# Expert matrices as one 4 MB transfer each, 32 KB per partition, in a mixture-of-experts step

### Which function is being tuned?

```python
def moe(h, w_router, b_router, w_gate, b_gate, w_up, b_up, w_down, b_down):
    ...
    top_v, top_i = lax.top_k(logits, TOP_K)
    top_w = jax.nn.softmax(top_v, axis=-1)
    comb = jnp.sum(jax.nn.one_hot(top_i, N_EXPERTS, dtype=jnp.float32) * top_w[..., None], axis=1)
    ...
    gate = jnp.einsum('td,edf->tef', t, w_gate) + b_gate
    up = jnp.einsum('td,edf->tef', t, w_up) + b_up
    gate = jnp.minimum(gate, SWIGLU_LIMIT)
    up = jnp.clip(up, -SWIGLU_LIMIT, SWIGLU_LIMIT)
    act = (up + 1.0) * gate * jax.nn.sigmoid(SWIGLU_ALPHA * gate) * comb[..., None]
    out = jnp.einsum('tef,efd->td', act, w_down) + comb @ b_down
```

### What does the change do?

The bytes that are loaded and the arithmetic stay. gate, up and the even experts' down become one transfer of 4 MB into two neighbouring slots, with one contiguous row of 32 KB to a partition; the odd experts' down, whose slots (11 and 0) don't touch, stays in two transfers of 2 MB, now with one row of 16 KB to a partition. A partition then holds eight neighbouring rows of a matrix instead of four, so the order of the contraction changes: h2 is written with its columns grouped by eight, and w_down is permuted on the host. PE waits for and releases gate and up whole; down is released by halves, and the even expert's next down waits for the second.

```diff
+    down = x['w_down'].reshape(1, NE, 4, P, 2, D).transpose(0, 1, 3, 2, 4, 5).reshape(1, NE, D, D)
...
-        HOME = ((9, 10, 6, 5, 4, 3), (7, 8, 1, 2, 0, 11))
+        HOME = (((9, 10), (5, 6), (3, 4)), ((7, 8), (1, 2), (11, 0)))
+        pairs = {a: at(f"pair{a}", RING + a * SLOT, [P, KD, D]) for a in (1, 3, 5, 7, 9)}
...
-        def half_of(w, i):
-
-            if i < 4:
-                return w.rearrange("(b p k) c -> b p (k c)", b=2, p=P)[i % 2]
-            return w.rearrange("(b q p k) c -> b p q (k c)", b=2, q=2, p=P)[i % 2]
+        def apart(turn, m):
+
+            a, b = HOME[turn][m]
+            return b != a + 1
+
+        def tile_of(turn, m, k):
+
+            a, b = HOME[turn][m]
+            return (ring[a] if k < 4 else ring[b])[:, k % 4] if apart(turn, m) else pairs[a][:, k]
+
+        def whole(w):
+
+            return w.rearrange("(p k) c -> p (k c)", k=KD)
+
+        def half(w, b):
+
+            return w.rearrange("(p b k) c -> b p (k c)", p=P, b=2)[b]
...
+            def load_matrix(w, turn, m):
+                a, b = HOME[turn][m]
+                sp.dma_start(pairs[a][:, :, :].rearrange("p k c -> p (k c)"), whole(w)).then_inc(unit_in[turn][m], 16)
+
+            def load_half(w, turn, b):
+                sp.dma_start(ring[HOME[turn][2][b]][:, :, :].rearrange("p k c -> p (k c)"), half(w, b))\
+                    .then_inc(unit_in[turn][2 + b], 16)
...
             sp.wait_ge(bank_full, first["y"] + 3)
-            for i in (0, 1, 2):
-                prefetch(0, i)
+            prefetch(0, 0)
             sp.wait_ge(sem("bias_ready"), 1)
             sp.wait_ge(bank_full, first["zT"] + 3)
-            prefetch(0, 3)
+            prefetch(0, 1)
             sp.wait_ge(sem("yc_ready"), 3)
-            for i in (4, 5):
-                prefetch(0, i)
-            for i in (0, 1):
-                prefetch(1, i)
+            prefetch(0, 2)
+            prefetch(1, 0)
...
-                        sp.wait_ge(unit_used[i], done)
-                        sp.dma_start(slot(turn, i), src).then_inc(unit_in[turn][i], 16)
+                    for m in range(2):
+                        sp.wait_ge(unit_used[m], done)
+                        load_matrix(W3[m][0, bass.ds(e, 1)].rearrange("e f c -> (e f) c"), turn, m)
+                    down = w_down[0, bass.ds(e, 1)].rearrange("e f c -> (e f) c")
+                    if turn == 0:
+                        sp.wait_ge(unit_used[3], done)
+                        load_matrix(down, turn, 2)
+                    else:
+                        for b in range(2):
+                            sp.wait_ge(unit_used[2 + b], done)
+                            load_half(down, turn, b)
...
-                    natural = lambda a: a.rearrange("p (r kk k) -> p r kk k", kk=2, k=2)
-                    pool.tensor_tensor(h2[:, tau, h].rearrange("p (kk r k) -> p r kk k", kk=2, k=2), natural(h_mid[:, h]),
-                                       natural(rb[:, 1, h]), ALU.add).then_inc(sem("h2_ready"), 1)
+                    natural = lambda a: a.rearrange("p (r kk k) -> p r kk k", kk=4, k=2)
+                    by_k = h2[:, tau, :].rearrange("p (kk r k) -> p r kk k", kk=4, k=2)[:, 64 * b_:64 * b_ + 64]
+                    pool.tensor_tensor(by_k, natural(h_mid[:, h]), natural(rb[:, 1, h]), ALU.add)\
+                        .then_inc(sem("h2_ready"), 1)
...
                     for k in range(KD):
-                        i = 2 * m + k // 4
-                        if k % 4 == 0:
-                            pe.wait_ge(unit_in[turn][i], 16 * pair + 16)
+                        if k == 0:
+                            pe.wait_ge(unit_in[turn][m], 16 * pair + 16)
...
-                        if k % 4 == 3:
-                            ins.then_inc(unit_used[i], 1)
+                    ins.then_inc(unit_used[m], 1)
...
-                    i = 4 + k // 4
-                    if k % 4 == 0:
-                        pe.wait_ge(unit_in[turn][i], 16 * pair + 16)
+                    if k == 0 or k == 4 and apart(turn, 2):
+                        pe.wait_ge(unit_in[turn][2 + k // 4], 16 * pair + 16)
...
                     if k % 4 == 3:
-                        ins.then_inc(unit_used[i], 1)
+                        ins.then_inc(unit_used[2 + k // 4], 1)
```

More of the change, by code:

```diff
@@ L47 @@
 NSLOT = 12
-UNITS_E = 6
 SCRATCH = 1024
@@ L151, in laid_out @@
             ("biases", np.tile(biases, (3, 1))), ("w_router", by_partition(x['w_router'][0], KD)),
-            ("b_router", x['b_router']), ("w_gate", x['w_gate']), ("w_up", x['w_up']), ("w_down", x['w_down']),
+            ("b_router", x['b_router']), ("w_gate", x['w_gate']), ("w_up", x['w_up']), ("w_down", down),
             ("norm_f_g", x['norm_f_g'])]
@@ L268, in build @@
         wrt = at("wrt", GA + 3584 + 224, [P, KD, NE])
-        END = RING + HOME[0][0] * SLOT
+        END = RING + HOME[0][0][0] * SLOT
         x_end = at("x_end", END, [P, 2, D])
@@ L373, in store_tokens @@
                 eng.dma_start(t[0].rearrange("(c j) d -> j c d", j=CH)[j], yo[rows, tau, :]).then_inc(sem("y_out"), 16)
-        W6 = [(w_gate, 0), (w_gate, 1), (w_up, 0), (w_up, 1), (w_down, 0), (w_down, 1)]
-        UNITS = ("g0", "g1", "u0", "u1", "d0", "d1")
+        W3 = (w_gate, w_up, w_down)
+        UNITS = ("gate", "up", "down", "down_end")
         unit_in = [[sem(f"{turn}_expert_{u}_in") for u in UNITS] for turn in ("even", "odd")]
         unit_used = [sem(f"expert_{u}_used") for u in UNITS]
-        def slot(turn, i):
-            r = ring[HOME[turn][i]][:, :, :]
-            if i < 4:
-                return r.rearrange("p k c -> p (k c)")
-            return r.rearrange("p (q k) c -> p q (k c)", q=2)
-        def half_of(w, i):
-            if i < 4:
-                return w.rearrange("(b p k) c -> b p (k c)", b=2, p=P)[i % 2]
-            return w.rearrange("(b q p k) c -> b p q (k c)", b=2, q=2, p=P)[i % 2]
+        def apart(turn, m):
[8 more added lines that the diff above has]
+            return w.rearrange("(p b k) c -> b p (k c)", p=P, b=2)[b]
         def lags(eng, g2, jj, i, n, x, m, signal):
@@ L459, in _, with prefetch @@
             load(wout[:, :, :].rearrange("p k c -> p (k c)"), w_out, "wout_in")
-            def prefetch(e, i):
-                sp.dma_start(slot(e, i), half_of(W6[i][0][0, e], i)).then_inc(unit_in[e][i], 16)
+            def prefetch(e, m):
+                load_matrix(W3[m][0, e], e, m)
+            def load_matrix(w, turn, m):
[4 more added lines that the diff above has]
+                    .then_inc(unit_in[turn][2 + b], 16)
             sp.wait_ge(sem("mod_sums"), 4)
@@ L487, in _ @@
             sp.wait_ge(bank_full, first["o3"] + 1)
-            prefetch(1, 2)
-            prefetch(1, 3)
+            prefetch(1, 1)
             sp.wait_ge(sem("x2_ready"), 4)
@@ L494, in _ @@
             sp.wait_ge(sem("h2_ready"), 4)
-            prefetch(1, 5)
-            prefetch(1, 4)
+            load_half(w_down[0, 1], 1, 0)
+            load_half(w_down[0, 1], 1, 1)
             def rounds_before(e):
@@ L926, in expert_round @@
             def expert_round(R, pair, turn):
-                def w(i):
-                    return ring[HOME[turn][i]]
                 pe.wait_ge(sem("XT_ready"), R + 1)
@@ L941, in expert_round @@
                     for k in range(KD):
-                        i = 2 * m + k // 4
-                        if k % 4 == 0:
-                            pe.wait_ge(unit_in[turn][i], 16 * pair + 16)
+                        if k == 0:
+                            pe.wait_ge(unit_in[turn][m], 16 * pair + 16)
                         for fq in range(4):
                             ins = pe.matmul(out[32 * fq:32 * fq + 32, :], XT[:, k % 2, (k // 2) * 32:(k // 2) * 32 + 32],
-                                            w(i)[:, k % 4, fq * QU:(fq + 1) * QU], start=False,
+                                            tile_of(turn, m, k)[:, fq * QU:(fq + 1) * QU], start=False,
                                             stop=(k == KD - 1), skip_group_check=True)
-                        if k % 4 == 3:
-                            ins.then_inc(unit_used[i], 1)
+                    ins.then_inc(unit_used[m], 1)
                     if m == 0:
@@ L972, in expert_round @@
                 for k in range(KD):
-                    i = 4 + k // 4
-                    if k % 4 == 0:
-                        pe.wait_ge(unit_in[turn][i], 16 * pair + 16)
+                    if k == 0 or k == 4 and apart(turn, 2):
+                        pe.wait_ge(unit_in[turn][2 + k // 4], 16 * pair + 16)
                     for dq in range(4):
                         ins = pe.matmul(pY[32 * dq:32 * dq + 32, :], actT[:, k % 2, (k // 2) * 32:(k // 2) * 32 + 32],
-                                        w(i)[:, k % 4, dq * QU:(dq + 1) * QU], start=False, stop=(k == KD - 1),
+                                        tile_of(turn, 2, k)[:, dq * QU:(dq + 1) * QU], start=False, stop=(k == KD - 1),
```

(8 more changed lines are left out.)

### Where does the old version spend its time?

The page is one execution under the profiler, slowest core; times in us unless marked ns, Lnnn a source line. Parts: engine busy times, 40 slices in busy tenths (PEclk is TensorE's granted clock), DMA queues, the critical chain, the costliest instruction groups (busy, mean ns, idle before and its releaser), DMA issues.

```text
span 1127.6 us, 32284 instructions
## 1 busy us (share of the span) xinstructions
PE 932.5 (83%) x13926; PEld 557.6 (49%) x13927; DVE 339.3 (30%) x819; ACT 240.3 (21%) x401; POOL 28.3 (3%) x29
## 2 busy tenths in 40 slices
PE   3899698799997878997878779999956999686873
PEld 1577574455553534553544445555523555353531
DVE  7899833322221111221212112222211222111213
ACT  4364722211111111111111101111100111110111
POOL 2001012000000000000000000000000000000000
PEclk8899799799998989999898989999988999998986
DMA  9738999899999999999999999999999999999996
GB/s 377 317 150 335 341 345 394 353 425 425 427 426 424 426 427 427 425 427 427 427 429 426 424 426 427 426 427 425 425 427 426 427 427 425 424 427 426 425 427 197
DMA packets 41936, 451.56 MB, mean 400 GB/s; under 512 B 4426, under 2 KB 4938, under 8 KB 6362
## 3 DMA queue, kind: packets, MB, share of 16 engines
q1 hardware_dynamic: 41162, 450.28, 96.1%
q10 hardware_dynamic: 432, 0.57, 0.2%
q0 software_dynamic: 320, 0.39, 0.2%
HBM read 448.27 MB, written 2.18 MB: 399 GB/s over the span
## 4 chain that ended last, share of the span: by engine, by line
PE 48%; DMA 33%; DVE 12%; SPq 3%; issue 2%; ACT 1%; DVEq 0%; ACTq 0%
DMA ring<-in_w_down 33%; PE ps L946 20%; PE ps L977 13%; PE ps L601 3%; PE ps L878 3%; SPq L515 3%; PE ps L825 2%; PE ps L678 2%; DVE scan_w L1384 2%; PE ps L812 1%; DVE upc L1537 1%; DVE acts L1541 1%; DVE upc L1534 1%; DVE actT L1545 1%; DVE scan_p L1386 1%
## 5 line engine op out<-in xcount | busy, mean ns | idle before, releaser
L946 PE MATMUL ps<-ring,XT 128*32 128x256 f32 x6528 | 404.1, 400 | 73.0 <-DMA ring<-in_w_gate 38.0
L946 PEld LDWEIGHTS ps<-ring,XT 128*32 128x32 f32 x6528 | 217.4, 115 | 226.3 <-DMA ring<-in_w_gate 44.5
L977 PE MATMUL ps<-ring,actT 128*32 128x256 f32 x3264 | 198.5, 395 | 30.5 <-DMA ring<-in_w_down 27.7
L977 PEld LDWEIGHTS ps<-ring,actT 128*32 128x32 f32 x3264 | 102.9, 113 | 110.6 <-DMA ring<-in_w_down 30.7
L1532 DVE TENSOR_SCALAR gcl<-ps 128x256 f32<-128x256 f32 x51 | 21.7, 425 | 274.7 <-PE ps L946 274.7
L1534 DVE TENSOR_SCALAR upc<-ps 128x256 f32<-128x256 f32 x51 | 21.7, 425 | 256.3 <-PE ps L946 256.3
L1217 ACT COPY selT<-ps 128x256 f32<-128x256 f32 x51 | 19.0, 372 | 337.0 <-PE ps L601 337.0
L1214 ACT ACTIVATE sgm<-gcl 128x256 f32<-128x256 f32 x51 | 21.3, 417 | 211.2 <-DVE gcl L1532 211.2
L1214 ACT ACT_TABLE_LOAD x51 | 65.4, 1283 | 3.1 <-DVEq L1495 2.3
L1219 ACT COPY ys<-ps 128x256 f32<-128x256 f32 x51 | 19.0, 373 | 211.4 <-PE ps L977 211.4
L922 PE MATMUL ps<-ys,selT 32*128 32x256 f32 x832 | 62.2, 415 | 0.5 <-ACT ys L1219 0.5
(11 more groups left out here) (250 smaller groups left out, 709.6 us busy)
## 6 DMA issues: line engine op xcount, KB each, us to landing
ring<-in_w_gate SPq DMA_DIRECT2D x64, 2048.0 KB, 29.3
ring<-in_w_up SPq DMA_DIRECT2D x64, 2048.0 KB, 34.8
ring<-in_w_down SPq DMA_DIRECT2D x64, 2048.0 KB, 38.5
ring<-in_w_ada SPq DMA_DIRECT2D x11, 2048.0 KB, 9.8
wout<-in_w_out SPq DMA_DIRECT2D x1, 4096.0 KB, 20.3
w<-in_w_in SPq DMA_DIRECT2D x2, 1536.0 KB, 21.3
wglu<-in_w_glu SPq DMA_DIRECT2D x1, 2304.0 KB, 13.6
spare<-in_w_ada SPq DMA_DIRECT2D x1, 2048.0 KB, 24.5
```

What stands on the lines that cost most here:

```text
L946: ins = pe.matmul(out[32 * fq:32 * fq + 32, :], XT[:, k % 2, (k // 2) * 32:(k // 2) * 32 + 32], w(i)[:, k % 4, fq * QU:(fq + 1) * QU], sta ...
L977: ins = pe.matmul(pY[32 * dq:32 * dq + 32, :], actT[:, k % 2, (k // 2) * 32:(k // 2) * 32 + 32], w(i)[:, k % 4, dq * QU:(dq + 1) * QU], st ...
```

### How fast was the old version?

| what | value |
|---|---|
| time, median of three | 1128.36 us |
| profiled execution's span | 1127.6 us |
| PE busy | 932.5 us (83%) |
| VectorE busy | 339.3 us (30%) |
| HBM read | 448.27 MB |
| mean rate over the span | 400 GB/s |
| main queue's share of the 16 engines' span | 96.1% |
| expert transfers, each matrix | 64 of 2048 KB |

### What was expected?

The prediction took the load stream as the bound, 30 experts x 29.5 = 885 us at 426 GB/s. About 0.6% of it, 5.5 us, was to go, the matmuls behind the last landing staying: 1122.5 us, range 1114 to 1131.

### Faster or slower?

New time over old: 0.9895, so faster.

| | before | after |
|---|---|---|
| time, median of four runs of each | 1128.84 us | 1117.23 us |
| lowest and highest | 1128.35 to 1129.87 | 1116.34 to 1117.57 |
| ratio, 95% interval | | 0.9895 (0.9881 to 0.9908) |
| profiled execution's span | 1127.6 us | 1115.3 us |
| mean rate over the span | 400 GB/s | 405 GB/s |

The change made the kernel faster by 1.05%, 11.6 us. In the profiled executions 12.3 us went: 10.06 us of them ahead of the last landing, 2.2 us behind it.

A forecast was written before the change was run, and what follows sets the result against it.

The forecast's parts named there:

- whatever a row and a transfer cost beyond their bytes: Load stream of the experts: same bytes in fewer rows and transfers, so only their extra cost is gained; taken as 5.5 us.
- The step that was too small: Load stream: of the 1.2% (10.4 us) if taken whole, the forecast took about 0.6%, 5.5 us.
- the one load that already had rows of 32 KB: w_out, before the stream, between 134 and 140 us: ran at 431 GB/s with engines busy, against 426 in the stream.
- the term: Load stream: gain from the faster rate, 885 x 0.012 = 10.4 us if taken whole.
- The first doubt: On the rate of w_out's load: 79 packets are a coarse sample, one reason to take 0.6% instead of 1.2%.
- The second ground: Expert matrices: only two thirds to all of a matrix's rows reach 32 KB, another reason to take 0.6%.
- the 3.69 us of matmuls behind the last landing: End of the kernel: the last expert's down still comes in halves, so these 3.69 us were to stay.
- stay full in spite of coarser release: DMA queue in the expert loop: gate and up released whole, some 2 us later, costing nothing while the queue has work.
- The start was said to hang on h2 and the logits: Start of the stream: it begins on h2 and the second tile's logits, not on the earlier loads.
- The way to a slower kernel: Load stream: wider-stride rows read no faster, engine finishes spread, coarser release empties the queue; about 1133 us, slower 0.16.

### Why was the prediction right in direction and range, and half as large as it should have been?

**The cause.** The load stream got faster because each row of a transfer (one contiguous run into one partition) costs about 10 ns on its DMA engine beyond its bytes, and an expert's 1,024 rows became 448 on the mean: 36 fewer on each of 16 engines, for 30 experts in the stream. The single DMA records of the traces, 225 to 995 us, show the cost: a row of 8 KB took 314.0 ns on the mean and one of 16 KB 614.9 ns in the kernel before, one of 32 KB 1,217.0 ns in the kernel after, so the same bytes in two rows take about 13 ns more than in one. The records overlap a little (they add up to 100.8% of the engines' time before, 100.3% after), so less than that is gained: in the same 770 us 14,891 data packets fewer went with 3.77 MB more, by which a row costs an estimated 9.4 ns.

The times of whole kernels lie on the same line. With the changed kernel's transfers kept and its rows cut to 16 KB (20 more an expert on each engine) the ratio to the kernel before rose from 0.9895 to 0.9950; with gate and up cut to rows of 8 KB read from nearly the same place (48 more) it rose to 1.0022. That is 0.0055 x 1128.3 / (30 x 20) = 10.3 ns and 0.0127 x 1128.3 / (30 x 48) = 10.0 ns a row. At 64 rows to an engine, the old layout, the line from 48 rows (0.9950) to 76 (1.0022) gives 0.9991; the kernel before, with PE only made to wait for both halves of gate and of up, measured 0.9989.

**It is the rows and not the transfers.** With rows of 16 KB the kernel took 1123.09 us with a matrix in one transfer and 1122.77 us with gate, up and the even experts' down in two, at 428 GB/s both times. The prediction said that the gain is whatever a row and a transfer cost beyond their bytes, and left open which. The transfer's part is nothing that these runs show: the 4-byte packets that end a transfer took 9 ns each in the trace, and one on each engine for 2.5 transfers fewer in 30 experts is an estimated 0.7 us, less than the 1.9 us that the interval leaves open.

**The step that was too small.** The prediction read 431 GB/s from the one load that already had rows of 32 KB, against 426 in the stream, and worked out 1.2% or 10.4 us from it. Then it took only 0.6%, 5.5 us, because 79 packets are a coarse sample and only two thirds to all of a matrix's rows get that long. The stream after runs at 431 GB/s, and the last landing came 10.06 us earlier: the term should have stood whole. The first doubt was fair for the rate, since one packet more or less in those 6 us is 5.5 GB/s, as much as the whole difference. But the times of the single packets in the same trace say it more finely: the 79 rows of that load took 1,216 ns on the mean, and two rows of 16 KB in the stream before 1,230, which is 1.1%. The second ground was the mistake. The odd experts' down ends at 16 KB, but it began at 8 KB, so its rows were halved like those of gate and up; what counts is how many rows go, not how long the new ones are. Rows of 32 KB throughout would have taken 40 rows an expert off each engine, and the change took 36. The forecast of 1122.5 us would have been 1117.6 with the term whole.

**What was left out.** The prediction kept the 3.69 us of matmuls behind the last landing, and elsewhere took the same 3.69 us for the time of a whole matrix. They were 32 matmuls, half a matrix, at a granted clock of 0.50; all 64 took 3.71 us at 1.00 earlier in the same chain. After the change the 32 took 1.98 us, and with the matmuls of the scatter behind them the end became 2.2 us shorter in the profiled execution: PE ran the 32 at a granted clock of 1.00 after a wait of 2.01 us, and not at 0.50 after one of 3.76 us. Over several runs the share of this is less certain. The kernel before, with PE only made to wait for both halves of gate and of up, gained 0.11% (0.01 to 0.21), about 1.2 us (0.1 to 2.4), so that rows (36 x 30 x 10 ns = 10.8 us) and end together make some 12 us, against 11.6 measured. That the whole wait is all of the shorter end is not shown: in that kernel's profiled execution, the slowest of its ten, the last wait was 3.94 us and the matmuls took 2.67 us.

**What held.** The queue was said to stay full in spite of coarser release: loads of the loop still landed 30 to 39 us after their issue, and the engines stayed 100% busy between 225 and 995 us. The start was said to hang on h2 and the logits: the last early load was issued at 208.03 us, 207.40 before. The way to a slower kernel, longer rows at a wider stride that read no faster, did not happen; rows 2 MB apart and rows in one place gave the same cost a row, 10.3 and 10.0 ns.

### What carries over to other kernels?

In a stream that keeps all DMA engines busy, count the rows (contiguous runs) of each transfer: here each costs about 10 ns on its engine, 1.6% of the 0.61 us that 16 KB take at 431 GB/s over 16 engines, and 0.8% at 32 KB. Where the trace keeps every packet, compare the times of packets of two sizes; that is finer than the rate of a short window. The size and number of transfers, between the 2 and 4 MB tried here, can then be chosen for the waits, as long as each still covers all 128 partitions and the queue stays full. Where the tail waits for a last transfer, look at the granted clock of what follows it.

### What was not expected of the hardware?

Each 4 MB transfer was cut into one of 2 MB into partitions 0 to 63 and one into 64 to 127, with the same rows of 32 KB. The stream then moved 226 GB/s between 225 and 995 us with the engines 100% busy, where single transfers over 128 partitions moved 431, and the whole kernel took 2041.17 us. So a busy share of 100% does not say that the engines run at their best: a packet of 32 KB took 2,495 ns on the mean instead of 1,217. The odd experts' down was left in transfers over all 128 partitions, and its packets of 16 KB took 620 ns at the median in that same stream, 614 in the kernel after; so it is the half of the partitions that is slow, and not the stream. The Trainium skill (SBUF — State Buffer, Door 1: The DMA port swizzle) says that a transfer's bandwidth depends on how many of 16 SBUF ports its partitions reach, and that partitions 0 to 63 reach only the 8 even ports and 64 to 127 the 8 odd ones. The doubled time of a packet agrees with that; no run here tried other sets of partitions.
